# Moving the norm multiplications, squares and table loads of the Strassen halves in an eight-core decoder step

## The diff under test

The eight full-width norm multiplications of a half (128x1088, behind the C22 adds, units (2,1) to (2,4) and (3,0) to (3,3)) become sixteen of 544 columns, placed behind the late operations and the hidden differences, one or two a unit. Ln's and Silu's tables are loaded by small operations placed before the first Ln and after the last Exp of chunk 1. `dve_T` keeps two of its four operations of half (1,1) in the down projection before it; the others go into its first unit, and around the first two units of a half the weight differences go behind the late operations. The squares of norm (4,1) go from ahead of conv(0) to between its first eight copies, their sums move with them, and the statistics and multiplications of the norms in the convolutions come two j later.

```diff
--- before.py
+++ after.py
@@ -62,7 +62,9 @@
 WOFF = {half: WI[(*half, 0, "gu", 0)] for half in WHALF}
 WSQ = (0, 1, 2, 3, 5, 9, 14, 15)
 WACC = {1: 1, 2: 2, 3: 3, 13: 4, 14: 5, 15: 6, 16: 7}
-WXN = [(2, 1), (2, 2), (2, 3), (2, 4), (3, 0), (3, 1), (3, 2), (3, 3)]
+WXN = {(2, 1): (0, 1), (2, 2): (2, 3), (2, 3): (4, 5), (2, 4): (6,), (2, 5): (7,), (2, 6): (8,), (2, 7): (9,),
+       (3, 1): (10, 11), (3, 2): (12, 13), (3, 3): (14, 15)}
+XORDER = (0, 4, 1, 5, 2, 6, 3, 7)
 WN = 272
 WA, WC = 0, 6
 NSUM = 2
@@ -566,9 +568,9 @@
         whalf(1, 1)
         whalf(2, 0)
         whalf(2, 1)
+        conv(0)
         for m in range(1, KT):
-            adds(4, 1, m, self.piece[("wdn", 2, 1, 3, 3)])
-        conv(0)
+            adds(4, 1, m, self.piece[("zin", 0, m // 3)])
         conv(1)
         whalf(3, 0)
         whalf(3, 1)
@@ -1481,7 +1483,7 @@
                 for n in range(3):
                     self.pe_acc(self.g[("zc", h, j, n)], wv[:, 0], h, n)
                     self.pe_acc(self.g[("zv", h, j, n)], wv[:, 1], h, n)
-                    self.pe_norm(4 + h, 1 - h, j * 3 + n)
+                    self.pe_norm(4 + h, 1 - h, j * 3 + n - 6)
             if j >= 2:
                 P = self.piece[("zb", h, (j - 2) // 2)]
                 self.wait_piece(P)
@@ -1538,9 +1540,6 @@
         self.act_whalf(1, 1)
         self.act_whalf(2, 0)
         self.act_whalf(2, 1)
-        for m in range(KT):
-            A.wait_ge(self.d_x, self.xdone[(2, 1, m)])
-            self.act_square(4, 1, m)
         self.act_conv(0)
         self.act_conv(1)
         self.act_whalf(3, 0)
@@ -1569,7 +1568,7 @@
         A.wait_ge(self.a_ln, n + 1)
         A.activation(self.rstd[:, n0:n0 + nsz], self.rstd[:, n0:n0 + nsz], AF.Exp, scale=-0.5).then_inc(self.a_rs, 1)
 
-    def act_square(self, k, h, m):
+    def act_square(self, k, h, m, tile=None):
 
         A = self.nc.scalar
         i = self.ni[(k, h)]
@@ -1584,7 +1583,7 @@
                     self.wait_acc(A, i - 1, 7)
                 A.wait_ge(self.pe_grp, self.done("norm", 0, 0, 2))
             dst = self.sq[m % 2]
-        A.activation(dst[:, :], self.x[:, h, m, :], AF.Square).then_inc(self.a_sq, 1)
+        A.activation(dst[:, :], self.x[:, h, m if tile is None else tile, :], AF.Square).then_inc(self.a_sq, 1)
 
     def act_wgu(self, t):
 
@@ -1645,12 +1644,15 @@
             k, h, n = self.wstat(t)
             n0, nsz = PC[n]
             i = self.ni[(k, h)]
+            if n == 0:
+                A.activation(self.warm[:], self.halfpi[:], AF.Ln)
             A.wait_ge(self.pe_grp, self.done("norm", k, h, n))
             A.activation(self.rstd[:, n0:n0 + nsz], self.ps[:, WA, 0:nsz], AF.Ln, bias=EPS, scale=1.0 / D).then_inc(self.a_ln, 1)
             if n == 2:
                 for nn, (n0, nsz) in enumerate(PC):
                     A.wait_ge(self.a_ln, 3 * i + nn + 1)
                     A.activation(self.rstd[:, n0:n0 + nsz], self.rstd[:, n0:n0 + nsz], AF.Exp, scale=-0.5).then_inc(self.a_rs, 1)
+                A.activation(self.warm[:], self.halfpi[:], AF.Silu)
 
     def act_whalf(self, f, h):
 
@@ -1876,7 +1878,10 @@
                 self.act_tmp(u)
                 A.activation(self.tmp[u % 4][:, 0:nsz], self.bank(self.g[("zv", h, j, n)])[:, 0:nsz],
                              AF.Copy).then_inc(self.a_t, 1)
-                self.act_norm(4 + h, 1 - h, j * 3 + n)
+                self.act_norm(4 + h, 1 - h, j * 3 + n - 6)
+                if h == 0 and j * 3 + n < KT:
+                    A.wait_ge(self.d_x, self.xdone[(2, 1, XORDER[j * 3 + n])])
+                    self.act_square(4, 1, j * 3 + n, XORDER[j * 3 + n])
         for m in range(KT if h == 0 else 0):
             A.wait_ge(self.d_xo, h * 24 + DOWN.index((m, 2)) + 1)
             self.act_square(5, h, m)
@@ -2061,6 +2066,9 @@
             self.dve_hT(WI[(f, h, e, "gu", 0)])
         if e == 0 or j > 0:
             self.dve_hT(t)
+        if (f, h) != (3, 1):
+            for o in WXN.get((e, j), ()):
+                self.dve_wnorm(*WNORM[(f, h)], o)
         if t - WOFF[(f, h)] in WACC:
             self.dve_wacc(*WNORM[(f, h)], WACC[t - WOFF[(f, h)]])
 
@@ -2069,24 +2077,24 @@
         V = self.nc.vector
         f, h, e, kind, j = WU[t]
         p = self.wprev(t)
-        if p is not None:
+        if (e, j) == (0, 0) and (f, h) != (3, 0):
+            self.dve_T(f, h, 2)
+        if p is not None and (e, j) not in ((0, 0), (0, 1)):
             self.dve_wsums(t + 1)
         if p is not None and WU[p][3] == "gu":
             self.dve_wlate(p)
         elif p is not None:
             self.dve_wadd(p, "P4", 0, 2)
-        if p is not None and (e, j) == (0, 0):
-            self.dve_T(f, h, 2)
+        if p is not None and (e, j) in ((0, 0), (0, 1)):
+            self.dve_wsums(t + 1)
         u3 = self.wu3[j % 2]
         for b in range(2):
             v = self.wcols(u3, b, 1)
             V.wait_ge(self.pe_grp, self.wdone("P5", t, b))
             V.wait_ge(self.a_w, self.aw[(t, "u3", b)])
             V.tensor_tensor(v, self.wps(WC, b, 1), v, ALU.add).then_inc(self.d_w, 1)
-        if p is not None and (e, j) == (0, 0):
+        if (e, j) == (0, 0) and (f, h) != (3, 0):
             self.dve_T(f, h, 3)
-        if (f, h) != (3, 1) and (e, j) in WXN:
-            self.dve_wnorm(*WNORM[(f, h)], WXN.index((e, j)))
 
     def dve_wsums(self, t):
 
@@ -2117,14 +2125,16 @@
         out = self.ssum if m == KT - 1 else self.rstd
         V.tensor_tensor(out[:, :], self.rstd[:, :], self.sq[m % 2][:, :], ALU.add).then_inc(self.d_acc, 1)
 
-    def dve_wnorm(self, k, h, ct):
+    def dve_wnorm(self, k, h, o):
 
         V = self.nc.vector
         dst = self.xn if k == 4 else self.xnh
-        if ct == 0:
+        ct, n = divmod(o, 2)
+        c = slice(2 * WN * n, 2 * WN * (n + 1))
+        if o == 0:
             V.wait_ge(self.a_rs, 3 * self.ni[(k, h)] + 3)
-        V.scalar_tensor_tensor(dst[:, h, ct, :], self.x[:, h, ct, :], self.gvec[:, k, ct:ct + 1], self.rstd[:, :],
-                               ALU.mult, ALU.mult).then_inc(self.d_norm, 3)
+        V.scalar_tensor_tensor(dst[:, h, ct, c], self.x[:, h, ct, c], self.gvec[:, k, ct:ct + 1], self.rstd[:, c],
+                               ALU.mult, ALU.mult).then_inc(self.d_norm, 1 + n)
 
     def dve_wadd(self, t, nm, b0, nb):
 
@@ -2195,8 +2205,8 @@
         for i, (m, n) in enumerate(DOWN):
             if i == (22 if (f, h) == (0, 0) and c in (5, 6) else 12) and kind in ("s5", "prep"):
                 self.dve_slot(kind, arg, s)
-            if (f, c, h) == (1, 7, 0) and i in (8, 12, 16, 20):
-                self.dve_T(1, 1, i // 4 - 2)
+            if (f, c, h) == (1, 7, 0) and i in (8, 16):
+                self.dve_T(1, 1, i // 8 - 1)
             if (f, c, h) == (1, 7, 0) and i in (18, 22):
                 self.dve_wsums(i // 4 - 4)
             self.dve_add(f, c, h, m, n)
@@ -2402,8 +2412,8 @@
                                             ALU.mult).then_inc(self.d_zl, 1)
                     t0 = n0 // NB
                     V.tensor_tensor(z[:, 2 + t0:2 + t0 + nsz // NB, :], gc, tm, ALU.mult).then_inc(self.d_t, 1)
-                    if 2 <= j <= 5:
-                        s = (j - 2) * 3 + n
+                    if 4 <= j <= 7:
+                        s = (j - 4) * 3 + n
                         self.dve_norm(4 + h, 1 - h, range(2 * s, 2 * s + 2))
                 V.wait_ge(self.d_t, self.tu[("z", h, j, 2)] + 1)
                 V.tensor_copy(z[:, 0:2, SH + 1:NB], z[:, 8:10, SH:NB - 1]).then_inc(self.d_zh, 1)
```

## What the kernel has to compute

```python
def _rmsnorm(x, g):
    return x * rsqrt(mean(x * x, axis=-1) + EPS) * g

def _ffn_half(x, g, w_gu, w_down):            # D_MODEL 1024, D_FF 4096
    gate, up = split(_rmsnorm(x, g) @ w_gu, 2)
    return (silu(gate) * up) @ w_down

def _conv_mixer(h, buf, w_in, conv_w, w_out):
    gb, gc, v = split(h @ w_in, 3)
    z = gc * v
    ...                                        # causal, 3 taps over z, seeded from buf
    return (gb * conv) @ w_out, z[-2:]

for i in range(2):
    x = x + 0.5 * _ffn_half(x, norm_g[i, 0], ffn_w_gate_up[i, 0], ffn_w_down[i, 0])
    x = x + mixer_i(_rmsnorm(x, norm_g[i, 1]))
    x = x + 0.5 * _ffn_half(x, norm_g[i, 2], ffn_w_gate_up[i, 1], ffn_w_down[i, 1])
y = _rmsnorm(x, final_norm_g)
```

## Baseline

| | |
|---|---|
| time, median of 3 (range) | 3160.36 us (3159.43 to 3160.77) |
| profiled execution: time / span of its slowest core | 3161.09 us / 3159.9 us |
| granted TensorE clock, all cores | 0.997 to 0.998 |
| TensorE (PE) matmul busy | 3087.3 us, 98% |
| VectorE (DVE) busy | 2393.5 us, 76% |
| ScalarE (ACT) busy | 1071.0 us, 34% |
| the chain that ended last | PE 91%, DVE 4%, issue 2% |
| a 128x544 addition of a product to x on VectorE (L2139) | 0.72 us |
| VectorE's `dve_T` operation (L2017), 128x2176 f16 | 1.28 us |
| idle time of VectorE in a gate-up unit that starts near 2128.8 us, without a norm multiplication | 0.25 us ahead of the C22 adds (L2085), 0.41 us ahead of the last weight difference (L2108) |
| ScalarE's table load ahead of an Ln (L1649) and of a Silu (L1609) | 1.28 us |

### Its profile

How to read it: one execution, slowest core, us unless ns; L and a number is a source line. 1 busy time by engine, 2 the same in 40 slices (tenths; PEclk the granted TensorE clock), 3 DMA queues, 4 the chain that set the end, 5 groups by cost and what they waited for, 6 DMA issues and landing times.

```text
span 3159.9 us, 72869 instructions; the slowest of 8 cores (3157.8 to 3159.9 us)
## 1 busy us (share of the span) xinstructions
PE 3087.3 (98%) x23476; PEld 2251.7 (71%) x23476; DVE 2393.5 (76%) x5323; ACT 1071.0 (34%) x2295; POOL 375.1 (12%) x496
## 2 busy tenths in 40 slices
PE   8999999999999999999999999999999999999998
PEld 5666666666666666787788787878666787878875
DVE  7677767766677757788888888888767688888865
ACT  4222322232322322434344434443311244344325
POOL 0002210002300002000000000000221000000002
PEclk9999999999999999999999999999999999999999
DMA  8754676665476744444444444444344444444444
GB/s 184 161 93 91 113 152 133 119 110 107 84 147 120 132 83 76 75 82 77 78 81 82 74 81 76 83 79 76 67 75 73 76 81 77 79 77 84 82 76 147
DMA packets 197083, 303.56 MB, mean 96 GB/s; under 512 B 97520, under 2 KB 134000, under 8 KB 196720
## 3 DMA queue, kind: packets, MB, share of 16 engines
q0 software_dynamic: 62640, 227.08, 43.8%
q1 hardware_dynamic: 132448, 69.58, 8.8%
q10 hardware_dynamic: 1632, 2.23, 0.3%
HBM read 497.92 MB, written 30.06 MB: 167 GB/s over the span
## 4 chain that ended last, share of the span: by engine, by line
PE 91%; DVE 4%; issue 2%; ACT 1%; POOL 1%; DMA 1%; DVEq 0%; SPq 0%; ACTq 0%; POOLq 0%
PE ps L1075 43%; PE ps L1047 33%; PE ps L1357 11%; PE ps L1502 2%; POOL sb_rstd L947 1%; DVE ps L2049 1%; DVE sb_x L2139 1%; DMA sb_x<-xT 1%; DVE sb_hidw L2053 1%; DVE sb_sum L2104 1%; PE ps L1446 0%; ACT sb_wu L1605 0%; PE ps L1327 0%; PE ps L1459 0%; PE ps L1423 0%
## 5 line engine op out<-in xcount | busy, mean ns | idle before, releaser
L1047 PE MATMUL ps<-sb_xnh,sb_wh 128*128 128x408 f16 (+1 forms) x4944 | 779.8, 318 | 0.3 <-ACT sb_tmp L1751 0.3
L1047 PEld LDWEIGHTS ps<-sb_xnh,sb_wh 128*128 128x128 f16 x4944 | 478.4, 98 | 274.1 <-issue 3.7
L1075 PE MATMUL ps<-sb_T,sb_sum 128*128 128x272 f16 x3648 | 472.1, 279 | 20.0 <-ACT sb_wu L1605 17.9
L923 POOL DMA_DIRECT2D sb_wh<-wpc x331 | 175.7, 531 | 2249.9 <-PE ps L1075 1387.6
L1075 PEld LDWEIGHTS ps<-sb_T,sb_sum 128*128 128x128 f16 x3648 | 354.1, 98 | 94.5 <-issue 29.7
L1991 DVE TENSOR_TENSOR sb_hid<-ps,sb_tmp 128x408 bf16<-128x408 f32 (+1 forms) x312 | 165.7, 534 | 318.0 <-PE ps L1047 229.6
L1751 ACT ACTIVATE sb_tmp<-ps 128x408 f32<-128x408 f32 (+1 forms) x312 | 144.9, 472 | 749.3 <-PE ps L1047 739.5
L1357 PE MATMUL ps<-sb_hid,sb_wbf 128*128 128x408 bf16 (+1 forms) x2400 | 374.2, 317 | 2.9 <-DVE sb_x L2001 2.7
L2139 DVE SCALAR_TENSOR_TENSOR sb_x<-ps,sb_x 128x272 f32<-128x272 f32 (+1 forms) x608 | 323.8, 577 | 56.1 <-PE ps L1075 49.2
L1628 ACT ACTIVATE ps<-ps 128x272 f32<-128x272 f32 x456 | 172.7, 382 | 536.2 <-PE ps L1075 419.0
L1075 PE MATMUL ps<-sb_xnh,sb_wh 128*128 128x272 f16 x2432 | 332.2, 279 | 1.7 <-ACT sb_wsg L1609 1.7
(11 more groups left out here) (245 smaller groups left out, 3705.1 us busy)
## 6 DMA issues: line engine op xcount, KB each, us to landing
sb_wh<-wpc POOLq DMA_DIRECT2D x331, 512.0 KB, 6.1
sb_wbf<-wpc POOLq DMA_DIRECT2D x98, 512.0 KB, 7.0
sb_cs<-w_cs SPq DMA_DIRECT2D x20, 408.0 KB, 6.5
sb_x<-xT SPq DMA_DIRECT2D x8, 544.0 KB, 15.0
w_xs<-sb_xn SPq DMA_DIRECT2D x16, 272.0 KB, 6.6
sb_U<-w_xs SPq DMA_DIRECT2D x128, 34.0 KB, 4.1
sb_xn<-w_ys SPq DMA_DIRECT2D x128, 34.0 KB, 5.7
yT<-sb_x SPq DMA_DIRECT2D x8, 544.0 KB, 2.8
```

The costliest lines, as they stand in the source:

```text
L923: G.dma_start(out=dst[p % NWBF][:, :], in_=self.d_wpc[self.piece_src[p]]).then_inc(self.ld_w[p % NWBF], 16)
L1047: mm = T.matmul(self.bank(g)[:, 0:nsz], w[:, k, :], xn[:, h, k, n0:n0 + nsz], start=(k == 0), stop=(k == KT - 1))
L1075: mm = T.matmul(self.ps[:, base + b, 0:WN], lhs[:, k, :], rhs[k], start=(nm in ("P1", "P5") and k == 0), stop=(k == 3), skip_group_check=True)
```

## Expected

TensorE was taken to bound the kernel, with only its standstill time to win. The terms 17 + 5 + 2.5 + 1.5 + 4 summed to 30 us, so 3130 us; it predicted 3131 us, range 3123 to 3144 us.

## Measured

Faster: a run takes 1.0% less time than it did.

The changed kernel took 3130.53 us, the median of 4 executions (3129.89 to 3131.18), beside 3160.51 us of the kernel before; the ratio is 0.9898 with a 95% interval of 0.9867 to 0.9928. That is 30.0 us less. Some executions of the kernels further down had a die at a lower clock, and all times here are medians of the others. The sum of the prediction, 30 us, was met; three of its terms were not, and their misses cancelled.

The account below looks back on a forecast made before the run.

Parts of the forecast that it names:

- The kernel gets faster, by 30 us, to 3131 us: Whole kernel: terms sum to 30 us won; predicted 3131 us, with chance 0.94 of being faster by over 0.2%.
- A gate-up unit with a multiplication costs 0.74 us more: Strassen halves: a unit with a norm multiplication takes 7.22 us, one without 6.48, through a late copy of P6.
- 28 multiplications cost 21 us, and 4 us of that stay in the new places: 17 us: Strassen halves: moved multiplications mostly fit VectorE's idle time; 1 us a half is left, so 17 us won.
- The table load ahead of Ln: 5 us: Table load before Ln: it costs 4.4 us of waits plus refilling, nearly all of which goes; 5 us won.
- Silu's load, moved ahead of the next unit, nets zero: Ahead of the next unit's seed copies: the load delays P6 by about what it gave back later; 0.
- Two T operations out of the queue ahead of half (1,1): 2.5 us: Before half (1,1), where TensorE waits 6.0 us: two operations of 1.28 us leave the queue; 2.5 us won.
- weight differences behind the late operations: 1.5 us: First units of the halves: weight differences placed behind the late operations win 1.5 us.
- The convolution: 4 us won: At conv(0): with the squares out of its way, 4 us of the 4.8 us of waits are won.
- The later norm statistics and multiplications in the convolutions: 0: Convolutions: the norm work placed later has room, so it costs and wins 0.
- The named way to the other side: Some 40 units: P3 0.7 us later, Silu load delaying P6, convolution multiplications blocking gates; 3167 us; slower by over 0.2%: 0.02.

## Review

### Why the prediction was right, and where it was wrong

The main cause of the measured outcome is the place of the norm multiplications in VectorE's order. Before, each stood between the C22 adds (on the fifth product of a unit) and the next weight differences. So it pushed back C12, a sum of the unit before that VectorE forms next, then ScalarE's Silu of C12, then ScalarE's copy of the sixth product, P6, for which TensorE waited. In 28 gate-up units this cost 0.73 us or more; of it the profile booked 17.9 us as waits for that copy, and the rest stands in no such row. In four down units it cost 0.96 us, with waits of 0.7 us for another late output, H2. With the multiplications alone put back, width and place, the kernel took 3153.06 us in place of 3130.53: 22.5 us of the 30. Behind the hidden differences, later in VectorE's order, they delay only the C22 adds; TensorE waits no longer for these, and nearly every unit keeps its 6.49 us.

- *The kernel gets faster, by 30 us, to 3131 us.* Measured 3130.53 us, 30.0 less. That it came out so close is luck: the multiplications won 6.3 us more than forecast and the first units of the halves 1.5 us more, while the convolution lost 3.8 us where 4 were to be won, 7.8 us the other way.
- *A gate-up unit with a multiplication costs 0.74 us more, through the chain multiplication, weight differences, C12, Silu, copy of P6.* Right: the units fell from 7.22 to 6.49 us. With sixteen half-wide operations put back in the old place, the chain and an 18.4 us wait for the copy came back, and the kernel took 3154.39 us; with eight full-wide ones in the new place it took 3133.67 us. The place makes the gain; the width is worth 3.1 us at most.
- *28 multiplications cost 21 us, and 4 us of that stay in the new places: 17 us.* This term was mis-sized; it measured 23.3 us. I counted the 28 waits for the copy as all the units that lose, and left 1 us a half for units where the idle time would not suffice. Before, all eight multiplications of a half cost time: seven gate-up units took 7.22 us or more, and the eighth operation, behind the C22 adds of (3,0), fell on the down unit after it, which went from 8.64 to 7.68 us. That is 28 x 0.73 + 4 x 0.96 = 24.3 us in place of 21. Afterwards the units with a multiplication took 6.49 or 6.52 us, but for three of 6.72 to 6.87 in all four halves; about 1.1 us was left over in all, not 4. Two of the three are units behind (3,1), as forecast; nothing showed behind (2,1) or behind (2,7). Even with full-width operations behind the late ones the two tightest units a half lost only 0.45 us each, so there was more room ahead of the C22 adds than the idle time of 0.25 us in front of them suggested.
- *The table load ahead of Ln: 5 us.* The traces bear it out: 1.25 us in the second down unit of chunk 1, in four halves, and the 4.4 us of waits behind Ln are gone. No run takes this part out.
- *Silu's load, moved ahead of the next unit, nets zero.* By the units this is right only as long as the multiplications stand in the old place: putting those back cost 23.3 us where the whole change had won 23.25 in these chunks, so nothing is left for the load. With them out of the way, the late load costs 0.50 us in unit (2,1) and nothing in the next, and the load ahead costs 0.98. Leaving it out made the changed kernel 1.4 us faster, 3129.14 us. Two parts of one change were not additive.
- *Two T operations out of the queue ahead of half (1,1): 2.5 us; weight differences behind the late operations: 1.5 us.* Measured 2.75 and 3.0 us in the traces. The second is twice the forecast; `dve_T` operations moved in the same units, and no run takes these parts apart, so whose the other 1.5 us are stays open.
- *The convolution: 4 us won, since the squares leave the way of the first copies.* This step failed. The copies did come at once, but the squares took GpSimd's additions with them into conv(0), and there VectorE's operations on SBUF alone stood still beside them: 0.78 us became 3.49, 1.35 became 3.37 twice, a copy of 2 columns took 2.51 us, and TensorE waited 9.0 us. Behind the wait its clock was granted at 0.50, and eleven matmuls (on the profiled core) took about 0.34 us in place of 0.17. The convolutions became 3.8 us longer. With this part undone the kernel took 3126.97 us. With six of the seven additions cut to 16 columns, and the squares where the change has them, it took 3118.91 us and the convolutions 237.3 us in place of 248.1 (244.3 before). So the additions in the new place cost 10.8 us, and what is left, the squares out of the way, is worth 244.3 - 237.3 = 7 us. The trace of the changed kernel bears this out, in which TensorE is 6.5 us ahead when its wait begins; but no run has short additions with the squares in the old place, where the squares too waited for the additions (1.52 us ahead of the last), so a part of the 7 us may be had without the move. The prediction followed ScalarE's queue and never asked where GpSimd's work would land.
- *The later norm statistics and multiplications in the convolutions: 0.* Near that: past the first 50 us of the convolutions the two kernels' matmuls keep their distance within 1.0 us, and at the end the changed one has gained 0.5. No run takes this part out alone.
- *The named way to the other side* (C22 adds delayed by 0.7 us, and with them the product P3 behind them, up to 3167 us) did not come: nearly all units in their new form take as long as those without a multiplication. Its other half, the convolution getting in its own way, did come, by another mechanism than the one named. Its 3167 us are not the sum of its terms either: 28 us taken back from the forecast give 3159, and the rest had no price.

By the Trainium skill, page SBUF — State Buffer, section Who interferes with whom, VectorE and GpSimd share one pair of SBUF ports under an exclusive lock; it is needed by VectorE operations in a two-port mode and, against a GpSimd operation that reads SBUF, by those with two SBUF inputs, and whoever comes second waits out the other's whole instruction. The trace agrees in this: the stretched operations are a copy, a tensor-scalar operation and two with both inputs in SBUF, each longer by 2.0 to 2.7 us, about one addition (5.13 us for two, 8.91 for three); and in the kernel before, adds with one input in PSUM ran beside the same additions at 1.42 us for three. That the short additions remove the cost shows that the additions cause it; that it is the ports and their lock is the page's statement, which no run here separates.

### What to carry to other kernels

Ask of a small operation in an in-order queue not how long it is but what stands behind it: here 1.34 us ahead of a weight difference cost 0.73 us in each unit that carried it, through three further steps, and in six of eight units cost nothing a few operations later, where the result behind it had slack. When an operation is moved, follow everything that depends on it: the squares went to a better place and took another engine's additions into the one stretch where VectorE works on SBUF alone. Keep GpSimd's elementwise work beside VectorE work that takes one input from PSUM, which here went on at its usual pace. Price a long wait of TensorE at more than its own length: the one of 9.0 us went together with 10.8 us in the convolutions, 1.5 of them from matmuls at the lower clock behind it. And price a table load in the order that the change itself makes: by the units the same load was neutral beside the multiplications in their old place, and it cost 0.48 us a half once they had moved.

### What the runs showed of the hardware

- A blocked VectorE operation shows in the profile as a long one, not as idle time: a copy of 128x2 took 2.51 us beside GpSimd's additions and 0.17 us without. With six of the additions cut to 16 columns VectorE's busy total was 2389.4 us, 11.7 less than the changed kernel's 2401.1, for the same VectorE instructions.
- The 544-column multiplication takes 0.78 us and the one of 1088 columns 1.34 us; in the old place two halves made a unit 0.13 us longer than one full operation (7.35 against 7.22 us).
- TensorE's granted clock was 1.00 up to its 9.0 us wait, fell to 0.50 (1.2 GHz) in it, and stayed there for the first matmuls behind it: 8 to 17 of 408 columns took 0.34 us each, by core and execution, then 0.17 us again. With the wait gone the granted clock stayed at 1.00 there.
- Those few matmuls make a stretch that no edit touches differ between executions: with the same 9.0 us wait the convolutions were 1.1 us longer in the kernel without the early Silu load than in the changed one, 0.9 of it behind the wait.
